# Hybrid attention and expert layer on eight cores: idle products, a shorter norm path, and a reordered second wave

**Profile.** How to read it: one execution, slowest core, us unless ns; L and a number is a source line. 1 busy time by engine, 2 the same in 40 slices (tenths; PEclk the granted TensorE clock), 3 DMA queues, 4 the chain that set the end, 5 groups by cost and what they waited for, 6 DMA issues and landing times.

```text
span 309.9 us, 4499 instructions; the slowest of 8 cores (305.2 to 309.9 us)
## 1 busy us (share of the span) xinstructions
PE 186.6 (60%) x1594; PEld 92.8 (30%) x1594; DVE 187.6 (61%) x532; ACT 106.8 (34%) x267; POOL 122.0 (39%) x110
## 2 busy tenths in 40 slices
PE   8899999999788955913950564055333242423314
PEld 6578994456545611401320110011100000000001
DVE  2766995274669357588379788876544445454550
ACT  4757432385343253111360332054121234112232
POOL 2042384151332178122450687066364544357000
PEclk9999999999997975675885555555555555555555
DMA  7999999999999999999999999999999999999980
GB/s 180 315 298 333 334 330 348 336 307 331 317 280 295 260 266 324 334 331 321 333 334 318 324 298 330 343 328 340 335 337 333 336 333 343 330 338 316 300 305 26
DMA packets 14742, 96.25 MB, mean 311 GB/s; under 512 B 1776, under 2 KB 2176, under 8 KB 5504
## 3 DMA queue, kind: packets, MB, share of 16 engines
q0 software_dynamic: 9824, 67.12, 66.2%
q1 hardware_dynamic: 4896, 28.84, 29.0%
HBM read 95.69 MB, written 0.26 MB: 310 GB/s over the span
## 4 chain that ended last, share of the span: by engine, by line
DMA 38%; PE 29%; DVE 17%; ACT 6%; issue 5%; POOL 3%; SPq 1%; POOLq 1%; DVEq 0%; ACTq 0%
DMA wo<-in_uv,expert 16%; DMA r<-in_wq 9%; DMA v_rows<-in_uv,tail 7%; PE ps L648 5%; DVE v_rows L1330 4%; DMA v_rows<-in_uv,expert 4%; PE ps L724 3%; DVE wo L1330 3%; POOL wo L1084 3%; DMA k_raw<-in_w_k 2%; PE ps L533 2%; ACT act_out L941 2%; PE ps L711 2%; PE ps L374 2%; PE ps L383 2%
## 5 line engine op out<-in xcount | busy, mean ns | idle before, releaser
L724 PE MATMUL ps<-v_rows,rstd_b 128*32 128x256 f32 x288 | 37.4, 611 | 63.0 <-ACT rstd_b L946 62.9
L1084 POOL DMA_INDIRECT v_rows<-in_uv,expert x35 | 47.2, 1348 | 63.1 <-PE ps L724 41.2
L724 PE MATMUL ps<-wo,rstd_b 128*32 128x256 f32 x224 | 28.9, 607 | 47.4 <-ACT rstd_b L946 40.4
L1330 DVE CUSTOM_DVE_ANT_0 v_rows<-v_rows,r 128x1024 f32<-128x1024 f32 x36 | 44.0, 1222 | 20.2 <-DMA v_rows<-in_uv,expert 19.8
L941 ACT ACTIVATE act_out<-act_in,stat 128x1 f32<-128x1 f32 x64 | 18.8, 294 | 107.8 <-DVE act_in L1330 107.8
L1084 POOL DMA_INDIRECT wo<-in_uv,expert x25 | 31.8, 1270 | 39.2 <-PE ps L724 23.8
L1330 DVE CUSTOM_DVE_ANT_0 wo<-wo,r 128x1024 f32<-128x1024 f32 x28 | 34.2, 1223 | 14.3 <-DMA wo<-in_uv,expert 13.2
L724 PEld LDWEIGHTS ps<-v_rows,rstd_b 128*32 128x32 f32 x288 | 7.2, 137 | 92.2 <-ACT rstd_b L946 89.5
L1342 DVE SCALAR_TENSOR_TENSOR wgt<-act_out,rgsum,gate 128x1 f32<-128x1 f32 x64 | 14.1, 220 | 31.3 <-ACT act_out L941 31.3
L946 ACT ACTIVATE rstd_b<-pairsum,wgt 128x32 f32<-128x32 f32 x64 | 20.6, 321 | 21.4 <-DVE wgt L1342 21.4
L724 PEld LDWEIGHTS ps<-wo,rstd_b 128*32 128x32 f32 x224 | 5.7, 137 | 69.2 <-ACT rstd_b L946 60.5
(11 more groups left out here) (234 smaller groups left out, 383.4 us busy)
## 6 DMA issues: line engine op xcount, KB each, us to landing
r<-in_wq SPq DMA_DIRECT2D x4, 2048.0 KB, 25.8
r<-in_w_q SPq DMA_DIRECT2D x4, 1024.0 KB, 20.3
r<-in_w SPq DMA_DIRECT2D x2, 2048.0 KB, 18.4
wo<-in_w_out SPq DMA_DIRECT2D x1, 4096.0 KB, 22.0
r<-in_xT SPq DMA_DIRECT2D x8, 256.0 KB, 6.9
r<-in_w_v SPq DMA_DIRECT2D x1, 1120.0 KB, 13.2
keys<-in_keys SPq DMA_DIRECT2D x2, 512.0 KB, 17.7
k_raw<-in_w_k SPq DMA_DIRECT2D x3, 256.0 KB, 6.6
```

Source lines behind the costliest of these rows:

```text
L724: mm = pe.matmul(ps[c * WT:(c + 1) * WT, MIX_BANK[wave], 0:QUARTER], spread[:, n % 4, :], v_part(n)[:, c * QUARTER:(c + 1) * QUARTER], sta ...
L1084: pool.indirect_dma_start(rows, None, table, bass.IndirectOffsetOnAxis(ap=at, axis=0)).then_inc(got, 16)
L1330: dve.tensor_tensor_reduce(u_part(n), u_part(n), h_reps[n // (TILES // 2)], 1.0, 0.0, ALU.mult, ALU.add, act_in[:, n:n + 1]).then_inc(S["d ...
```

**Starting point.**

| what | value |
|---|---|
| time, median of 3 | 312.07 us (312.0 to 313.59) |
| profiled execution | 311.74 us, span of its slowest core 309.9 us |
| cores | 305.2 to 309.9 us |
| TensorE, VectorE busy | 186.6 us (60%), 187.6 us (61%) |
| ScalarE, GpSimd busy | 106.8 us (34%), 122.0 us (39%) |
| DMA moved | 96.25 MB, 67.12 MB of it by the gathers' queue |

**Computes.**

```python
def reference(x, ...):
    a = rms_norm(h, ln1_g[l])
    proj = a @ w_in[l]                       # keys, values, gates, queries
    o_n = nsa_attention(...)                 # compressed, selected and window branches
    o_s = swa_attention(...)                 # sliding window of 128 keys, with sinks
    h = h + jnp.concatenate([o_n, o_s], axis=-1) @ w_out[l]
    h = h + peer_ffn(rms_norm(h, ln2_g[l]), peer_wq[l], peer_keys[l], peer_u[l], peer_v[l])
    return rms_norm(h, lnf_g)

def peer_ffn(h, wq, keys, u, v):             # 8 heads, 16 experts each, of 16384
    q = (h @ wq).reshape(B, T, PEER_HEADS, 2, PEER_DKEY // 2)
    s = jnp.einsum('bthcd,hcnd->bthcn', q, keys)
    ...                                      # top 16 of each half, top 16 of their 256 sums
    uc = u[ec]
    act = jax.nn.gelu(jnp.einsum('cd,ced->ce', hc, uc))
    vc = v[ec]
    return jnp.einsum('ce,ced->cd', gc * act, vc)
```

**Patch.**

- TensorE's idle products: seven more near the start of the first projection (`idle_products`), and three after each of the last four u halves, with one behind each of three of the last mixes (`keep_busy`).
- The sums of squares for the first norm are spread to all partitions by one product with ones; ScalarE takes the root and VectorE the reciprocal with one correcting step on all 512 columns. The turned copy `rstd`, one value per token on its partition, is then picked from the diagonal. Before, GpSimd raised a turned sum to the power -0.5 and a product with a diagonal matrix spread it.
- GpSimd fills two columns of `first_got` before the first expert gather, once each of the first two key scores is made.
- The second wave's output projection gets bank 6 of its own, its first pieces move in between the turns, and the queries, turns and scores of routing group 1 move behind it, into the mixes of tiles 1, 2, 4 and 5.
- Routing runs in three parts, after tiles 8, 10, 11 for group 1, after 15, 18, 20 for group 2 and after 27, 30, 32 for group 3.
- The last result is multiplied by its gain while the norm is still being summed.

```diff
+FILLERS = 7
+ROUTE_FIRST, ROUTE_SECOND, ROUTE_REST = {8: 1, 15: 2, 27: 3}, {10: 1, 18: 2, 30: 3}, {11: 1, 20: 2, 32: 3}
...
-    OUT_BANK = 3
+    OUT_BANK = 3, 6
-    PQ_BANK, PQT_BANK, PS_BANK = (0, 2), (4, 5), (3, 4, 6, 3)
+    PQ_BANK, PQT_BANK, PS_BANK = (3, 2), (4, 5), (3, 4, 6, 3)
...
+                    if k == 0:
+                        idle_products(FILLERS)
...
+                    if wave:
+                        pe.wait_ge(S["shifted"], STEPS - 1)
...
-            for t in range(TT):
-                mm = pe.matmul(ps[:, SPREAD_BANK, t:t + 1], square_sum[:, t * P:(t + 1) * P], ones[:, 0:1], start=True, stop=True)
-            mm.then_inc(S["squares_summed"], 1)
+            pe.matmul(bank(SPREAD_BANK), ones, square_sum, start=True, stop=True).then_inc(S["rstd_spread"], 1)
             project_low(KW)
-            pe.wait_ge(S["diagonal"], 1)
-            pe.matmul(bank(SPREAD_BANK), ones, diag_r, start=True, stop=True).then_inc(S["rstd_spread"], 1)
...
             weigh(3)
-            peer_queries(0, 1, (0,))
             turn(8)
             turn(9)
-            peer_queries(0, 1, (1,))
+            project_out(1, PAIRS)
             turn(10)
+            project_out(1, PAIRS + 1)
             turn(11)
             weigh(4)
-            pe.wait_ge(S["scores_left"], 1)
-            project_out(1, PAIRS)
-            project_out(1, PAIRS + 1)
+            project_out(1, PAIRS + 2)
             weigh(5)
             weigh_compressed(1)
-            project_out(1, PAIRS + 2)
             project_out(1, PAIRS + 3)
             for b in range(PAIRS):
                 project_out(1, b)
-            turn_queries(0, 1)
-            peer_scores(0, 1)
             start_mix(0)
+            pe.wait_ge(S["scores_left"], 1)
+            def keep_busy(products):
+
+                for _ in range(products):
+                    pe.matmul(ps[:, IDLE_BANK, 0:P], ident, ident, start=True, stop=True)
+
             for n in range(TILES):
+                if n == TILES - SPLIT:
+                    for k in range(SPLIT):
+                        pe.wait_ge(u_got[k], 16)
+                        keep_busy(3)
                 mix(n)
+                if TILES - SPLIT <= n < TILES - 1:
+                    keep_busy(1)
+                if n in (1, 2):
+                    peer_queries(0, 1, (n - 1,))
+                if n == 4:
+                    turn_queries(0, 1)
                 if n == 5:
+                    peer_scores(0, 1)
                     turn_h(1)
...
-            act.copy(rstd_b[:, :], bank(SPREAD_BANK)).then_inc(S["rstd_kept"], 1)
+            act.wait_ge(S["consts_set"], 3)
+            act.activation(rstd_b[:, :], bank(SPREAD_BANK), ACT.Sqrt, bias=eps[:, 0:1], scale=1.0 / D).then_inc(S["rstd_kept"], 1)
...
-            keep_queries(1)
             act.wait_ge(S["attended"], 2)
             keep_out(act, 1, NSA_PS[1], 0)
-            keep_queries_turned(1)
             gate_exponentials(0)
...
             for n in range(TILES):
                 tile(n)
+                if n == 4:
+                    keep_queries(1)
+                if n == 5:
+                    keep_queries_turned(1)
...
-            pool.wait_ge(S["mean_kept"], 1)
-            pool.tensor_tensor(rstd[:, :], ms[:, :], half[:, :], ALU.pow).then_inc(S["rstd_set"], 1)
...
+            for y in range(2):
+                pool.wait_ge(S["s_made"], y + 1)
+                pool.memset(first_got[:, y:y + 1], 0.0)
...
-            dve.wait_ge(S["rstd_set"], 1)
-            dve.wait_ge(S["ident_set"], 1)
-            dve.tensor_tensor(diag_r.rearrange("p (t q) -> p t q", t=TT), ident.unsqueeze(1).to_broadcast([P, TT, P]),
-                              rstd[:, :].unsqueeze(2).to_broadcast([P, TT, P]), ALU.mult).then_inc(S["diagonal"], 1)
...
+            dve.wait_ge(S["rstd_kept"], 1)
+            own_step.add(dve.reciprocal(rstd_b[:, :], rstd_b[:, :]))
+            own_step.wait()
+            near, step = t_n[:, 0, :], t_n[:, 1, :]
+            own_step.add(dve.scalar_tensor_tensor(out=near, in0=bank(SPREAD_BANK), scalar=D * EPS, in1=rstd_b[:, :], op0=ALU.add, op1=ALU.mult))
+            own_step.wait()
+            own_step.add(dve.tensor_tensor(near, near, rstd_b[:, :], ALU.mult))
+            own_step.wait()
+            own_step.add(dve.tensor_scalar(step, near, -0.5 / D, 1.5, ALU.mult, ALU.add))
+            own_step.wait()
+            dve.tensor_tensor(rstd_b[:, :], rstd_b[:, :], step, ALU.mult).then_inc(S["rstd_set"], 1)
+            dve.wait_ge(S["rstd_set"], 1)
+            keep_raw(0)
+            keep_raw(1)
+            dve.wait_ge(S["ident_set"], 1)
+            for t in range(TT):
+                cols = slice(t * P, (t + 1) * P)
+                dve.tensor_tensor_reduce(t_n[:, 0, cols], rstd_b[:, cols], ident, 1.0, 0.0, ALU.mult, ALU.add,
+                                         rstd[:, t:t + 1]).then_inc(S["rstd_turned"], 1)
...
+                    dve.wait_ge(S["f_squared"], 2)
+                    own_step.add(dve.tensor_tensor(f_gained, ps[:, MIX_BANK[wave], 0:QUARTER], gainf, ALU.mult))
                     dve.wait_ge(S["f_root"], 1)
-                    dve.reciprocal(stat[:, col:col + 1], stat[:, col:col + 1]).then_inc(S["f_rstd"], 1)
+                    dve.reciprocal(rstd_f, rstd_f).then_inc(S["f_rstd"], 1)
+                    own_step.wait()
+                    dve.wait_ge(S["f_rstd"], 2)
+                    dve.tensor_scalar(done, f_gained, rstd_f, None, ALU.mult).then_inc(S["f_done"], 1)
...
                 weights(n)
-                if n == 8:
-                    route_first(1)
-                    route_second(1)
-                if n == 15:
-                    route_first(2)
-                    route_second(2)
-                if n == 27:
-                    route_first(3)
-                    route_second(3)
+                if n in ROUTE_FIRST:
+                    route_first(ROUTE_FIRST[n])
+                if n in ROUTE_SECOND:
+                    route_second(ROUTE_SECOND[n])
+                if n in ROUTE_REST:
+                    route_rest(ROUTE_REST[n])
```

More of the change, by code:

```diff
@@ L145, in program @@
     xT = part(r1, 0, KD, SEQ)
-    diag_r = part(r1, KD * SEQ, SEQ)
     squares, square_sum = part(r1, KD * SEQ, 2, SEQ), part(r1, KD * SEQ + D, SEQ)
@@ L175, in program @@
     half = sb("half", [P, TT])
-    ms = sb("ms", [P, TT])
     rstd = sb("rstd", [P, TT])
@@ L251, in program @@
     names = ("zeroed ones_set ident_set pairsum_set places_set wrapped dist_made kc_high kc_low vc_high vc_low squared x_high x_low k_high k_low v_high v_low consts_set rstd_set "
-             "own_scaled squares_added squares_summed mean_kept diagonal rstd_spread rstd_kept "
+             "own_scaled squares_added rstd_spread rstd_kept rstd_turned "
              "projected raw_kept blocks_put0 blocks_put1 blocks_ready x_own_set local_turned q_made q_kept q_turned qT_kept gates_exp k_kept v_made v_kept "
@@ L269, in program @@
     SWA_PS, NSA_PS = ((0, 0), (1, P)), ((1, 0), (1, 2 * P))
-    OUT_BANK = 3
+    OUT_BANK = 3, 6
     H_SUM_BANK, HT_BANK, H_REP_BANKS = (1, 7), (4, 5), ((0, 5), (1, 7))
-    PQ_BANK, PQT_BANK, PS_BANK = (0, 2), (4, 5), (3, 4, 6, 3)
+    PQ_BANK, PQT_BANK, PS_BANK = (3, 2), (4, 5), (3, 4, 6, 3)
     FIRST_PQ, FIRST_PS = (0, 2), (3, 4)
     routing = lambda i, c: ps[:, FIRST_PS[c], 0:NK] if i == 0 else ps[:, PS_BANK[i], c * NK:(c + 1) * NK]
-    MIX_BANK, F_SUM_BANK = (0, 1), 2
+    MIX_BANK, F_SUM_BANK, IDLE_BANK = (0, 1), 2, 7
     H_COL, F_COL = (3, 6), (9, 12)
@@ L385, in project_low, with idle_products @@
                 mm.then_inc(S["projected"], 1)
+            def idle_products(n):
+                for _ in range(n):
+                    pe.matmul(ps[:, SPREAD_BANK, 0:P], zeros, zeros, start=True, stop=True)
             def project_compressed():
@@ L491, in project_out @@
                 for c in range(4):
-                    mm = pe.matmul(ps[c * WT:(c + 1) * WT, OUT_BANK, 0:QUARTER], oT[:, b, wave_tokens(wave)],
+                    mm = pe.matmul(ps[c * WT:(c + 1) * WT, OUT_BANK[wave], 0:QUARTER], oT[:, b, wave_tokens(wave)],
                                    wo[:, b, c * QUARTER:(c + 1) * QUARTER], start=(b == PAIRS), stop=(b == PAIRS - 1))
@@ L498, in _ @@
             pe.wait_ge(S["zeroed"], 1)
-            for _ in range(WARM_UPS):
-                pe.matmul(ps[:, SPREAD_BANK, 0:P], zeros, zeros, start=True, stop=True)
+            idle_products(WARM_UPS)
             project_compressed()
@@ L856, in _ @@
             put_blocks(act.copy, 0)
+            act.wait_ge(S["rstd_turned"], TT)
             for t in range(TT):
@@ L1321, in route_second, with route_rest @@
                 dve.tensor_scalar(gate[:, i, :], best[:, :], best[:, 0:1], None, ALU.subtract).then_inc(S["gated"], 1)
+            def route_rest(i):
                 own_step.wait()
@@ L1374, in _ @@
             add_squares(2, KD)
-            dve.wait_ge(S["squares_summed"], 1)
```

(32 more changed lines are left out.)

**Effect.** Run time went down by 1.5%.

In ten runs of each on one chip, the changed kernel took 0.9847 times what the kernel before took, 95% interval 0.9808 to 0.9887. On the 312.07 us of before that is 307.3 us. Its comparable times, profiled executions among them, ran from 306.68 to 309.47 us, against 310.68 to 313.59 us. (In six of the ten runs of the changed kernel some cores showed a lower clock and the time was 315.99 to 319.57 us; the ratio leaves such runs out on both sides.) The profiled execution took 308.96 us; its slowest core spanned 307.2 us, and the mean of the eight spans fell from 307.05 to 304.75 us. The two profiled executions are thus 2.8 us apart (311.74 to 308.96 us), less than the 4.8 us of the ratio, and sizes read off the traces account for less.

The account below looks back on a forecast made before the run. The prediction took the kernel as bound by what its DMA engines move. It summed 312.1 - 3.5 (starved stretch) - 0.8 (end) - 0.5 (routing) = 307.3 us, between 304.5 and 310.3.

Parts of the forecast that it names:

- Bound by transfers: Whole kernel: DMA engines nine tenths busy in nearly every slice, holding 320 to 340 GB/s between 116 us and the end.
- 3.5 us from the starved stretch: From 93 to 116 us, 4.0 us of transfer lost; moving group 1's queries behind the gathers brings back about 3.5 us.
- Nothing from the first norm and the fillers: Start: they save TensorE under 1 us, ahead of weights whose transfers are bound by the rate anyway, so no gain.
- 0.8 us at the end: After the last landing, from 304.53 us to the last store: warm products and the earlier gain take off about 0.8 us.
- At most 0.5 us from routing in parts: Around slice 23, at 298 GB/s: routing in parts gives back VectorE's long block, at most 0.5 us.
- The slower outcome, a late correction of the norm: Correction's five passes reach value projection late, TensorE's row and the gathers slip 5 us: 314 us; chance of slower 0.05.

**Why the total was right and several of its terms were not.**

**The main cause of the gain: gathers are no longer held back between 92 and 116 us.** GpSimd could fill slot 8 and the four slots in wo only after TensorE's last attention products and the second output projection, and the expert queries of group 1 stood ahead of them. With those queries behind, slot 8 is gathered at 100.24 us for 104.02 (mean of eight cores) and the first mix starts at 104.54 us for 110.34. The rate from 100 to 108 us is 321 GB/s for 278. With the order put back and all else kept, the kernel took 0.9969 times the time of before, against 0.9859 and 0.9847 for the whole change on two other chips; the order alone took 0.9933. By the middles no other part moves the ratio as much. The bank of its own and the new order were only tried together.

**Bound by transfers: held.** From 116 to 290 us the mean rate was 329.5 GB/s before and 329.4 after: the same, though the stage began nearly 6 us sooner. The last gather was issued only 2.3 us sooner (279.19 for 281.52 us). The lead is spent waiting for transfers; what counts is bytes moved earlier. (The forecast's 320 to 340 GB/s from 116 us on passes over some slices: they range from 298 to 343 GB/s before the last.) The Trainium skill (HBM Reference, Specifications) states some 358 GB/s for each core when both of a pair stream, and the trace's steady 329 to 336 GB/s lies under that.

**3.5 us from the starved stretch: too much for the order alone.** The forecast took 3.40 + 1.93 us of queries out of slot 8's way and expected it some 5 us sooner. It came 3.8 us sooner, 3.4 us of them by the order: from the first expert queries to slot 8 it took 21.72 us before and 18.34 us after. The 3.40 us were those of a core whose clock had fallen to 0.79; five of the eight cores needed only 1.93 us. The loss, too, was read off one core, the slowest. Over eight cores the rate from 92 to 116 us rose from 291.5 to 323.6 GB/s, which is 24 x (323.6 - 291.5) / 323.6 = 2.4 us. Alone, the order gave 1.9 us by the medians (1.0 to 3.1 us by the interval of its ratio). Taken out of the whole it cost 3.4 us (0.011 x 306.8), but that sets ratios of two chips against each other.

**Nothing from the first norm and the fillers: wrong by about 1.5 us.** The step took the wait for the expert query weights to hold on every core, as on the profiled one. It did not. The products of the first expert queries, before, on core 7 (the profiled one) and core 1:

```profile
82.83 2.83 PE L662 MATMUL ps<-r 128*32 128x128 f32 x96 [1.84 <-DMA r<-in_wq]
```

```profile
83.99 2.83 PE L662 MATMUL ps<-r 128*32 128x128 f32 x96
```

The same on core 1 after:

```profile
81.49 2.83 PE L666 MATMUL ps<-r 128*32 128x128 f32 x96 [0.68 <-DMA r<-in_wq]
```

Before, on four of eight cores (1, 2, 4 and 5), TensorE came to these products after their weights and set the start of the gathers. Two things made it late. Two rounds of extra products for the norm cost 0.84 us, on every core: from the third projection to the query projection it took 27.36 us before and 26.52 us after. And on five cores the granted clock in the first 20 us was 0.83 or 0.91 of full. On core 1 TensorE stood idle for 1.29, 0.29 and 0.98 us between its first products, waiting for x and the weights to be split, and the clock fell to half from 12 to 16 us:

```profile
8.00:12.00 4.00, 2.59 (x6) 1.60 (x7) 2.12 (x4) 2.14 (x5) 0.00 (x0) 0.71 0.93 348
12.00:16.00 4.00, 4.00 (x11) 3.07 (x10) 3.36 (x6) 2.59 (x4) 0.00 (x0) 0.50 0.92 224
```

With the fillers it was 1.00 on all eight cores of the changed kernel, and the third projection started at 20.90 us for 23.26 on core 1. The Trainium skill (TensorE: Matmul & The Clock Gate, Part 1) says that "the default state is throttled, and activity releases the throttle"; the trace agrees. But seven fillers do not make sure of it. Of the variants that kept them, the one with the order put back had two cores at 0.91, the one with whole routing three, and one without idle products at the end one. With whole routing the third projection started at 21.84 us in the mean on chip 2, later than the 21.09 us of before on chip 1.

With the first norm and the start put back, the kernel took 0.9902 of before, beside 0.9859 for the whole change on that chip, 1.5 us by the medians; the intervals overlap (0.9868 to 0.9937 and 0.9823 to 0.9896). Its first gather came 1.51 us later: 0.84 us are the norm's products, the rest is the start, which spreads as much between profiled executions (third projection at 20.59 to 21.84 us in the mean with the fillers, 21.09 to 21.36 us without). On that chip no core of the changed kernel waited for the query weights. On the chip of the forecast all eight did, and the first products started only 0.40 us sooner than before (81.90 for 82.30 us).

**A term that the forecast left out: 0.54 us at the first gather.** Before, GpSimd issued it 0.81 us after the experts were known, having waited 4.99 us. In the changed kernel it fills two columns of `first_got` first, and issues it after 0.28 us. Core 1 before, then after:

```profile
90.39 0.16 DVE L1289 SCALAR_TENSOR_TENSOR expert<-topi 128x1 uint32<-128x1 uint32 x1
...
91.36 0.98 POOL L1084 DMA_INDIRECT v_rows<-in_uv,expert  x1 [4.99 <-DVE expert L1289]
```

```profile
87.18 0.10 POOL L1122 MEMSET first_got<- 128x1 f32 x1 [1.09 <-PE ps L681]
...
87.89 0.16 DVE L1310 SCALAR_TENSOR_TENSOR expert<-topi 128x1 uint32<-128x1 uint32 x1
...
88.33 0.98 POOL L1102 DMA_INDIRECT v_rows<-in_uv,expert  x1 [1.05 <-DVE expert L1310]
```

From the first expert queries to the first gather it took 7.37 us on every core of the two kernels without these fills (before, order alone), and 6.83 us on all but one of the cores of the seven profiled kernels with them. That is more than half of the 0.95 us by which the first gather came sooner on the forecast's chip. What the fills give in total time was not tried.

**0.8 us at the end: right in the usual case, but not on every core.** Without any idle products at the end the ratio was 0.9883 beside 0.9859, 0.7 us, though the intervals overlap. At the higher clock the last mix gives 0.44 us and the last sum 0.21 us; the earlier gain gives 0.06 us (from the last sum to the result 1.60 us before, 1.54 us with the earlier gain and no idle products). From the fourth last mix to the end it took 8.5 to 8.9 us on six cores, 9.3 on one, and 9.2 before on most. But the forecast took warm products as free. The one between each two mixes takes 0.49 us and fills what the warm mix saves, and on the core whose clock stayed low it cost 1.2 us, 10.41 for 9.2 us.

**At most 0.5 us from routing in parts: about right by the rate, perhaps too little by the times.** The rate from 176 to 192 us rose from 319 to 329 GB/s, 0.5 us; with the routing whole and all else changed it was 316 GB/s, 0.6 us. Yet that kernel took 0.9924 of before, 2.0 us more than the 0.9859 of the whole change on another chip, with some 0.6 to 3.5 us between them by the two intervals. And from 192 to 290 us the rate fell from 331 to 329 GB/s after the change, so in this pair of profiles the stage as a whole moved no more. How much this part is worth stays open.

**The slower outcome, a late correction of the norm, did not come.** VectorE's five passes ended in time: the row of products from the third projection to the query projection has no wait in it and is shorter than before.

The errors ran against each other: about 1.5 us missed at the front, perhaps more at the routing, and about as much too many for the order. That the sum met the measured time to a few tenths of a microsecond is in part luck.

**What to carry to other kernels.**

In a kernel bound by transfers, look for the stretches where too few are out, and ask which engine holds back the buffers that the next ones need; put that engine's other work behind it. Check every core, not the slowest alone, before calling a wait for data the rule: here four of eight cores had none. The same goes for the length of an instruction: the 3.40 us of the slowest core were 1.93 us on five others. An idle product pays where the engine has time to spare; between these mixes, which followed each other, it took back what the clock gave.

**What the runs showed of the hardware that was not expected.**

The gathers were held back longest where the clock was low. Before, on cores 0, 2 and 7, the granted clock from 92 to 100 us was 0.79 (on core 7 TensorE had stood idle for 0.55, 0.51 and 1.34 us just before), and the first half of group 1's queries took 3.40 to 3.53 us where the other five cores, at 1.00, took 1.93 us. Those three gathered slot 8 at 104.32 to 106.04 us, the others at 101.20 to 104.07 us. With the changed kernel's order put back it was four cores, one at 0.57. In the changed kernel the clock was 1.00 on all eight cores there, and slot 8 came within 99.09 to 101.45 us. Slot 8 came 5.1 and 6.0 us sooner on cores 0 and 7, 2.9 us on core 2, and 0.2 to 4.3 us on the others: the stretch was relieved most on the two slowest cores.

The chips differ more than this change moves: the kernel before had medians of about 312, 310.83 and 306.75 us on three of them, and the kernels profiled there moved 329 GB/s from 116 to 290 us on the first and some 336 GB/s on the third. A variant means something only beside its reference on the same chip.
